# Attention of the first tower: value products ahead of all three rounds of transposes

**Profile.** One profiled execution on the slowest core, in us unless ns is written; L12 is line 12 of the kernel. 1 busy time (PEld: TensorE's weight loads), 2 busy tenths in 40 slices (PEclk: granted clock), 3 DMA queues, 4 the chain that ended last, 5 costly groups with the idle time before them and its releaser, 6 DMA issues.

```text
span 2810.0 us, 39846 instructions
## 1 busy us (share of the span) xinstructions
PE 2734.7 (97%) x14772; PEld 2222.2 (79%) x14772; DVE 1585.0 (56%) x2305; ACT 1133.4 (40%) x1892; POOL 1122.0 (40%) x554
## 2 busy tenths in 40 slices
PE   6999999999999999999999999999999999999998
PEld 4856788888888856688888887678888888888887
DVE  4976576565646575388454755756624643533143
ACT  4347532121222536542233524664423444443242
POOL 1399133333332377144444331004444443444443
PEclk8999999999999999999999999999999999999999
DMA  7500033232323320035454231003544532222222
GB/s 290 212 6 1 31 120 135 105 135 105 133 106 121 112 97 1 23 119 198 170 194 153 83 114 38 1 16 113 194 151 147 195 113 88 85 97 97 97 96 76
DMA packets 85851, 307.25 MB, mean 109 GB/s; under 512 B 9936, under 2 KB 13392, under 8 KB 84816
## 3 DMA queue, kind: packets, MB, share of 16 engines
q1 hardware_dynamic: 85424, 301.78, 29.9%
q10 hardware_dynamic: 288, 3.55, 0.3%
HBM read 299.78 MB, written 2.10 MB: 107 GB/s over the span
## 4 chain that ended last, share of the span: by engine, by line
PE 87%; DVE 6%; ACT 3%; issue 2%; DMA 1%; SPq 1%; POOL 0%; DVEq 0%; ACTq 0%; POOLq 0%
PE psum L1909 28%; PE psum L2095 16%; PE psum L1477 13%; PE psum L2115 8%; PE psum L1749 3%; PE psum L1502 2%; PE psum L1798 2%; PE psum L1821 2%; PE psum L1572 2%; PE psum L1601 1%; PE psum L1965 1%; PE psum L1709 1%; DVE psum L2255 1%; PE psum L1768 1%; DVE in_lo L2245 1%
## 5 line engine op out<-in xcount | busy, mean ns | idle before, releaser
L716 POOL TENSOR_TENSOR w_lo<-w_raw,w_hi 128x1024 fp32r<-128x1024 f32 x346 | 872.5, 2522 | 1607.4 <-ACT w_hi L802 1607.3
L802 ACT ACTIVATE w_hi<-w_raw 128x1024 fp32r<-128x1024 f32 x346 | 367.4, 1062 | 1201.2 <-PE psum L1909 539.0
L2360 DVE CUSTOM_DVE_ANT_0 mod_w<-mod_w,conditions 128x1024 f32<-128x1024 f32 x176 | 300.4, 1707 | 3.3
L2341 DVE SCALAR_TENSOR_TENSOR residual<-psum,modulation,residual 128x512 f32<-128x512 f32 (+1 forms) x150 | 99.6, 684 | 338.4 <-PE psum L2115 143.0
L2095 PE MATMUL psum<-in_hi,w_hi 128*128 128x512 f32 x672 | 261.5, 389 | 0.0
L2095 PE MATMUL psum<-in_lo,w_hi 128*128 128x512 f32 x672 | 261.4, 389 | 0.0
L2095 PE MATMUL psum<-in_hi,w_lo 128*128 128x512 f32 x672 | 259.1, 389 | 0.0
L1909 PE MATMUL psum<-in_hi,w_hi 128*128 128x512 f32 (+1 forms) x720 | 253.9, 355 | 1.5 <-DVE scratch L2674 1.3
L1909 PE MATMUL psum<-in_lo,w_hi 128*128 128x512 f32 (+1 forms) x720 | 253.8, 354 | 0.0
L1909 PE MATMUL psum<-hidden_hi,w_hi 128*128 128x512 f32 (+1 forms) x720 | 250.2, 355 | 1.1 <-DVE hidden_lo L2640 0.9
L1909 PE MATMUL psum<-in_hi,w_lo 128*128 128x512 f32 (+1 forms) x720 | 251.2, 354 | 0.0
(11 more groups left out here) (328 smaller groups left out, 5843.8 us busy)
## 6 DMA issues: line engine op xcount, KB each, us to landing
w_raw<-stream_dram SPq DMA_DIRECT2D x346, 512.0 KB, 4.0
mod_w<-mods_dram SPq DMA_DIRECT2D x176, 512.0 KB, 3.3
mixer_space<-first_mods_dram SPq DMA_DIRECT2D x12, 512.0 KB, 14.9
small_w<-small_w_dram SPq DMA_DIRECT2D x2, 2048.0 KB, 14.0
in_hi_space<-dft_x_dram SPq DMA_DIRECT2D x2, 2048.0 KB, 8.7
residual<-tokens_dram ACTq DMA_DIRECT2D x1, 3072.0 KB, 10.8
in_lo_space<-first_mods_dram SPq DMA_DIRECT2D x4, 512.0 KB, 16.2
conditions<-conditions_dram SPq DMA_DIRECT2D x2, 1024.0 KB, 11.2
```

The costliest lines, as they stand in the source:

```text
L716: nc.gpsimd.tensor_tensor(wlo[:, (j % 2) * 1024:(j % 2 + 1) * 1024], raw3[:, j, :], whi[:, (j % 2) * 1024:(j % 2 + 1) * 1024].bitcast(F32) ...
L802: nc.scalar.activation(whi[:, (j % 2) * 1024:(j % 2 + 1) * 1024], raw3[:, j, :], ACT.Copy).then_inc(hi_ready, 1)
L2341: last = nc.vector.scalar_tensor_tensor(res3[:, m, s0:s1], bank(2 * (t % 2) + b, c1=s1 - s0), M(block_, chunk, m, 1 - b), res3[:, m, s0:s1 ...
L2360: nc.vector.tensor_tensor_reduce(w_tile, w_tile, cvec[:, 0:D], 1.0, 0.0, ALU.mult, ALU.add, dots[:, q:q + 1]).then_inc(mod_done, 1)
```

**Starting point.**

| | us |
|---|---|
| three runs, lowest, median, highest | 2812.04, 2813.51, 2814.37 |
| the profiled execution | 2811.96 |
| its span in the trace | 2810.0 |
| loop of layer 0, from the first scores in it to the first matmul behind it | 177.07 to 324.93: 147.86 |
| loop of layer 1, the same | 1045.85 to 1164.73: 118.88 |

**Computes.**

```python
def mla_attend(qn, qr, kn, kr, v):          # 8 heads; 64 + 32 query/key dims, 64 value dims
    s = einsum("bqhd,bkhd->bhqk", qn, kn) + einsum("bqhr,bkr->bhqk", qr, kr)
    p = softmax(s * ATTN_SCALE, axis=-1)
    return einsum("bhqk,bkhd->bqhd", p, v)
# layer 0: 512 latent queries over 768 keys, and 256 context queries over the 256 context keys
# layer 1 (the last): the latent queries alone, over 768 keys
```

**Patch.** In every iteration, TensorE's value products of unit d - 1 are issued ahead of all rounds of transposes of unit d. No instruction is added or taken away, and the other engines' orders stay as they are.

```diff
@@ -1848,12 +1848,10 @@
                         scores(d + 1)
                     if d in before:
                         project(before[d])
-                    if d < n_units:
-                        turn(d, (0, 1))
                     if d:
                         pv(d - 1)
                     if d < n_units:
-                        turn(d, (2,))
+                        turn(d, (0, 1, 2))
                     if d in behind:
                         project(behind[d])
                     for x in ln_stages(layer, d):
```

**After the run.** The kernel now needs 0.75% more time.

The changed kernel takes 2833.94 us (median of 4 runs, 2831.96 to 2834.78); the kernel before, measured beside it, 2812.78 us. The ratio is 1.0075, 95% interval 1.0063 to 1.0087: 21.2 us slower. The same program run again beside the first experiments gave 2832.15 us against 2813.44 us, a ratio of 1.0071 (1.0054 to 1.0088): 18.7 us. The first profile of the changed kernel has a span of 2832.7 us, 22.7 us above that of before, the second 2830.3 us.

A forecast was written before the change was run, and what follows sets the result against it. TensorE, busy 97% of the span, was taken to bound the kernel. The terms 10.4 + 1.7 + 2.2 + 3.4 = 17.7 us on the profiled 2811.96 gave 2829.7, as a median 2831 us; range 2824 to 2838.

The forecast's parts named there:

- No slack on TensorE: Both loops: TensorE idles 9.9 us in all, nearly all at the ends; every new wait in the middle is paid in full.
- Round 2 waits for the emptying of its bank: Long units: round 2 can start 1.38 us after round 0, a new wait of 0.50 us.
- One step between kinds of work is saved: Long units: rounds and value products no longer interleave, saving 0.10 us; net 0.40 us each, 10.4 us for 26 in the middle.
- The value chain and a late VectorE in layer 0's middle: Layer 0's middle: three value waits of 0.2 us and four iterations delayed 0.28 us; 1.7 us, bounds 0 and 10.
- The ends: Loop ends: low part late behind LayerNorm work; net 3.4 us in layer 0, 2.2 us in layer 1; bounds -5 and +10.
- The clock does not fall in the middle: Loop middles: clock stays at 1.00; the rival, all 31 new waits lowering it, gave 2883 us, chance 0.03.
- story of short pauses: Skill's account of frequent short pauses between matmul groups making the clock fall and rise; the clock rival, 2883 us, chance 0.03.
- The rule of rotating banks: Three rounds: rotation overlaps emptying with the next group; alone it would make them free, sum 7 us; overlap covers under half.
- No difference: Rival: round 2's wait is hidden within round 1's 0.44 us; time of before or up to 7.3 us more; chance 0.05.
- faster: Rival: earlier value products start the value chain earlier and waits at loop ends vanish, about 4.7 us; 2809 us; chance 0.02.
- The sum: Whole kernel: middle rounds 10.4, value chain 1.7, ends 2.2 and 3.4, together 17.7 us slower.

The follow-up runs named there:

- twin runs: Kernel before plus one extra small matmul ahead of round 0 of each unit: 2828.49 us with 64 columns of weights, 2820.00 us with 128.

**Why the prediction was right, point by point.**

- *No slack on TensorE, so a new wait is paid in full.* Right. The added work of round 1 done twice, hidden, and the shorter emptying, gained, both show that the wait is on the path.
- *Round 2 waits for the emptying of its bank.* Right in place, releaser and count, and shown by three runs: one round put back removes it, work hides in it, a shorter emptying shortens it. The wait is 0.47 us against 0.50, since the round trip is 1.34 and not 1.38 us: 0.70 to the emptying and 0.04 back, where the prediction had 0.64 and 0.15. The idle time shown is 0.25 us against 0.34.
- *One step between kinds of work is saved, 0.10 us.* Wrong. Interleaved or not, this iteration has two changes of width, and those are what costs. Its net is +0.47 us (7.54 to 8.01 us), not 0.40. Where keys are projected ahead of the products (six iterations of layer 1) two changes of width fall away and the net is 7.71 - 7.54 = 0.17 us. Around a short unit two are added: 0.29 us with no wait at all. Together 31 x 0.47 + 7 x 0.29 - 6 x 0.30 = 14.8 us, where the prediction had 31 x 0.40 = 12.4.
- *The value chain and a late VectorE in layer 0's middle, 1.7 us.* Wrong: no wait of L1807 there, and only two waits of L1798 in its middle stand above 0.25 us (0.30 and 0.34; in the repeated run 0.60 and 0.34). What is measured there, 7.6 us, is 12 x 0.47 + 6 x 0.29 = 7.4: the change of widths took the place of this term, and the two errors nearly cancelled, which is luck. The chain is close, though: with round 2 behind the projection it stopped TensorE four times in the middle, 1.2 us in all.
- *The ends, 3.4 and 2.2 us.* 3.3 and 3.7. The mechanism was right in both (the low part behind LayerNorm work; 2.54 us idle shown, 2.8 expected). In layer 1 the 1.5 us above it are the clock behind that wait, named and left to the range: with the pause filled the end is 2.2 us longer than before.
- *The clock does not fall in the middle.* Right: after the first pause no ten-microsecond stretch of either loop is below 0.98 until the wait of 2.54 us. The Trainium skill's story of short pauses that swing the clock (TensorE: Matmul & The Clock Gate, section A second HAM failure mode) did not come true with one pause in each iteration, 0.47 us long and shown as 0.25 us idle.
- *The rule of rotating banks.* The three rounds do rotate, and 0.47 us of the emptying stay bare. The measurement decides: rotation hides an emptying only if the work between two uses of a bank is at least as long as its round trip, here 1.34 us.
- *The rivals.* No difference and faster both needed a round trip under 0.44 us; it is 1.34. The waits at the ends did not vanish but grew, as ScalarE's copy of the sums does stand behind the later emptying: in the iteration ahead of the wait of 2.54 us the value products are through at 1171.79, and their copy starts at 1173.85, behind round 0's emptying and the exponential.
- *The sum.* 17.7 us forecast. The loops took 20.6 and 19.5 us more. Laid beside the runs with the pauses filled, the stretch behind the first pause lost 3.2 us to the clock in the first execution of the changed kernel and 1.8 in the second, against 1.7 before, and the end of layer 1 another 1.5 and 1.3. Without this clock the two are 17.6 and 18.1 us longer. 3.0 us of the first profile's 22.7 lie behind the loops in stretches of low clock that the change doesn't make. That the total fits so well is partly luck: rounds and widths took 2.4 us more than their term and the value chain 1.7 less.

**What to carry to other kernels.**

Before moving work on a saturated engine, ask what it covered: here 1.68 us of value products stood over a bank's round trip of 1.34 us, and a single round of transposes on the other side of them decided 20 us. Put work of the same weight width side by side; each change between 64 and 128 columns cost 0.12 to 0.17 us here. A pause of TensorE near 3 us is worth filling with empty work, because the clock behind it cost another 1.7 us before and 1.8 to 3.9 us in three executions with the changed order.

**What the runs showed of the hardware.**

- In these loops a weight load is made ahead, under the matmuls of the kind before, only within one width. A change between 128x128 and 128x64 costs 0.12 to 0.13 us in the twin runs, and 0.15 to 0.17 in the iterations that gained or lost two of them.
- The clock behind one and the same pause varies from execution to execution: the scores behind 3.1 to 3.2 us of idle time took 4.35 us to the next start before, 5.42 and 3.78 in two executions of the changed kernel, 2.78 with the pause filled. The wait of 2.5 us at the end of layer 1 brought a fall in the two executions of the changed kernel, but none where round 1 was done twice, round 0 emptied in part, or the projection put ahead of round 2 (no ten-microsecond stretch there below 0.98). Why one pause brings it and the next does not stays open.
- Identical stretches far from the change differ by 1.4 to 3.0 us between executions, by low clock behind pauses of 1.5 and 1.6 us, which is as much as several of the effects studied here. The loops' lengths in the traces separated them; the total time alone would not have.
